# Gate and up weights of a mixture-of-experts layer read in runs of 8192 bytes instead of 2048

## The chip, the cores and the metric

The kernel runs on one core of one Trainium2 chip. The metric is the device time of one execution in microseconds (us), from launch to the last output; lower is better. TensorE is called PE in the rows, its weight loads PEld, VectorE DVE, ScalarE ACT, GpSimd POOL and SyncE SP.

## The reference

One decoder layer on 256 tokens of width 2048, all in float32: two groups of attention heads, an output projection, then a mixture of experts with a gated MLP, and a last norm.

```python
D_MODEL, SEQ, N_GROUPS, EXPERTS_PER_GROUP, N_EXPERTS, D_EXPERT = 2048, 256, 4, 4, 16, 512
for l in range(DEPTH):                       # DEPTH = 1
    h = rmsnorm(x, attn_norm_g[l])
    proj = h @ w_in[l]
    ...
    x = x + jnp.concatenate([fo, mo], axis=-1) @ w_out[l]
    x = x + hier_moe(rmsnorm(x, ffn_norm_g[l]), w_group_router[l], ..., w_gate[l], w_up[l], w_down[l])
return rmsnorm(x, final_norm_g)

def hier_moe(h, ...):                        # top-1 of 4 groups, then top-2 of its 4 experts
    ...
    hid = jax.nn.silu(jnp.einsum('td,edf->tef', t, w_gate)) * jnp.einsum('td,edf->tef', t, w_up)
    y = jnp.einsum('tef,efd->td', hid * combine[:, :, None], w_down)
```

`w_gate` and `w_up` are 16 x 2048 x 512 (67 MB each), `w_down` is 16 x 512 x 2048 (67 MB).

## The kernel before

The layer runs in three stages. The first, about 330 us, makes q, k and v for four groups of heads and the attention of each. The second, to about 408 us, is the output projection (16 slots of `w_out`), whose result is added to `x`, the tile of the residual stream: 128 tokens on the partitions, two halves, 2048 columns. The third is the mixture of experts: eight pairs of experts, one pair after the other.

**Weights in slots.** SyncE (SP) loads all weights in slots of 1 MiB: 128 partitions of 2048 float32. A slot of gate or up holds 512 of the 2048 rows of one expert's matrix, as four blocks of 128 rows: partition p holds rows p, 128 + p, 256 + p and 384 + p of the 512, each a run of 512 numbers (2048 bytes) in memory. A slot of down holds 128 rows of 2048 numbers, so each partition is one run of 8192 bytes. In the third stage 16 slots go round (6 of `early_a` and `early_b`, 6 of `ring`, 4 of `extra`), with four more for the first pair alone (`y_sum` twice, `gfin`, `y_slots`). A pair takes 24 slots: 8 of gate, 8 of up, 8 of down, of which the last two are loaded in halves. SP waits with slot j until slot j - 16 is used (`moe_used`, counted by TensorE).

**The order of TensorE in a pair** is written out in `pair`. `gather(c)` (c = 0 to 3) picks the up to 64 tokens of each of the two experts out of `x` and turns them at once: for each of four blocks of 128 columns of `x` and each half of the tokens, it loads those 128 columns as the weights and streams the 128 columns of `pickD` (a 0/1 choice times the norm's factor). VectorE multiplies the result with the norm's gain (`gT`) into `xeT`, of which block kd holds 128 of the 2048 inputs. Gathers 0 and 1 stand ahead of the first slot of gate, 2 and 3 after the first and second. Then come the products with gate (L1296), the scatter of the previous pair's result (L1308), the products with up (L1296), four transposes (L1319) and the products with down (L1329). The two experts use the two halves of the output's partitions. Each float32 product of a gather stands in the trace as two records, each with a weight load of its own.

**The router** works on `x` turned by `new_xT` in the output projection: 32 transposes of 128 columns of `x` (L1196, one record each), copied to `newT`, multiplied with the router's weights `wr` in `route`.

Both `xeT` and `newT` must have the 2048 inputs in the order in which the weights have them. Before, block kd holds inputs 128 kd to 128 kd + 127.

Of the kernel before, what the change touches and what calls it, by code (L numbers as in the profile page):

```python
# [28 lines left out]
P = 128  # L29
T = 256  # L30
HALF = T // P
D = 2048
KD = D // P
# [5 lines left out]
NE = 16  # L39
# [4 lines left out]
NG = 4  # L44
# [11 lines left out]
KPS = SLOT // 512  # L56
# [24 lines left out]
QUAD = 32  # L81


def small_table(i):

    r = np.arange(P)
    table = np.zeros((P, C_N), np.float32)

    def put(name, a):
        a = np.asarray(a).reshape(len(a), -1)  # L90
        table[:a.shape[0], COLS[name].start:COLS[name].start + a.shape[1]] = a

    put("ident", np.eye(P))
    put("tri", r[:, None] <= r[None, :])
    put("ones", np.ones((P, P)))
    put("strict", r[:, None] < r[None, :])
    put("add4", r[:, None] % QUAD == np.arange(NG + NE)[None, :])
    put("window", np.tile(np.arange(CAP), (P, 1)))
    put("ramp", np.tile([4, 3, 2, 1], (P, 1)))
    put("steps", np.tile([CAP, 2 * CAP, 3 * CAP], (P, 1)))  # L100
    gains = np.concatenate([i[n].reshape(-1) for n in ("attn_norm_g", "fox_out_norm_g", "moba_out_norm_g",
                                                       "ffn_norm_g")])
    put("gT", gains.reshape(3 * KD, P).T)
    put("wf", i["w_in"][0, :, 3 * D:].reshape(KD, P, FOX).transpose(1, 0, 2))
    routers = np.concatenate([i["w_group_router"][0], i["w_expert_router"][0].reshape(D, NE)], 1)
    put("wr", routers.reshape(KD, P, NG + NE).transpose(1, 0, 2))
    put("bf", np.tile(i["b_forget"], (P, HALF)))
    put("rb", np.tile(np.concatenate([i["b_group_router"].reshape(-1), i["b_expert_router"].reshape(-1)]), (P, HALF)))

    relT = np.zeros((BUCKETS + 1, HEADS), np.float32)  # L110
    relT[:BUCKETS, FOX:] = i["rel_bias"].T
    relT[BUCKETS] = 1.0
    put("relT", relT)

    dist = np.arange(-(P - 1), T)
    d = np.maximum(dist, 0)
    exact = BUCKETS // 2
    ratio = np.log(np.maximum(d, 1).astype(np.float32) / exact) / np.log(128 / exact)
    large = np.minimum(exact + (ratio * (BUCKETS - exact)).astype(np.int32), BUCKETS - 1)
    bucket = np.where(d < exact, d, large)  # L120
    onehot = np.zeros((BUCKETS + 1, 384), np.float32)
    onehot[bucket[dist >= 0], np.nonzero(dist >= 0)[0]] = 1.0
    onehot[BUCKETS, :dist.size][dist < 0] = NEG
    put("onehot", onehot)
    return table


def layer(nc, x_in, xT_in, small_in, w_in, w_out, w_gate, w_up, w_down, g_final, out):
    ctx = ExitStack()
    with ctx:  # L130
# [7 lines left out]
        def sb(name, shape, dt=F32, until=ctx):  # L138
            return until.enter_context(nc.sbuf_tensor(name, shape, dt))
# [16 lines left out]
        pickD = sb("pickD", [P, HALF, 2 * CAP])  # L156
# [15 lines left out]
        x = sb("x", [P, HALF, D])  # L172
# [12 lines left out]
        def of(name, rows_=P):  # L185
            return small[0:rows_, COLS[name]]

        ident, tri, ones, strict = of("ident"), of("tri"), of("ones"), of("strict")
        tri_ones = small[:, COLS["tri"].start:COLS["ones"].stop]
        window, ramp, gT = of("window"), of("ramp"), of("gT")  # L190
        wf, wr = of("wf"), of("wr")
# [79 lines left out]

        w_in_v = w_in.rearrange("o (j k p) n -> (o p) j k n", p=P, k=KPS)
        w_out_v = w_out.rearrange("o (j k p) n -> (o p) j k n", p=P, k=KPS)
        w_gate_v = w_gate.rearrange("o e (j k p) f -> p (o e) j k f", p=P, k=KPS)
        w_up_v = w_up.rearrange("o e (j k p) f -> p (o e) j k f", p=P, k=KPS)
        w_down_v = w_down.rearrange("o e (k p) d -> p (o e) k d", p=P)
        gT_cols = COLS["gT"].start

# [9 lines left out]
        def moe_slot(j, first=False):  # L288

            if first and MOE_RING <= j < MOE_RING + ONCE:
                s = j - MOE_RING
                return (y_sum[:, 0, :], y_sum[:, 1, :], gfin[:, :], y_slots)[s], once_in[s], 0
            turn, s = divmod(j if first and j < MOE_RING else j - ONCE, MOE_RING)


            if s < EARLY:
                to = early_a[:, s, :] if s < 4 else early_b[:, s - 4, :]  # L300
            elif s < EARLY + RING:
                to = ring[:, (SLOTS_IN + SLOTS_OUT + s - EARLY) % RING, :]
            else:
                to = extra[:, (0, 2, 1, 3)[s - EARLY - RING], :]
            return to, moe_in[s], turn

        def tokens_of(cols):
            return cols.rearrange("p (k t) -> p k t", k=2)
# [19 lines left out]
        def _(sp):  # L328
# [33 lines left out]
            def moe_operands(j, pair, j_in_pair, first):  # L362


                c, e = divmod(j_in_pair, 2)
                n = KD // KPS
                w, c = ((w_gate_v, c), (w_up_v, c - n), (w_down_v, c - 2 * n))[min(c // n, 2)]
                src = w[:, bass.ds(2 * pair + e, 1), c]
                dst, landed, _ = moe_slot(j, first)
                if w is w_down_v:  # L370
                    return dst, src.rearrange("p o d -> p (o d)"), landed
                return dst.rearrange("p (k f) -> p k f", k=KPS), src.rearrange("p o k f -> p (o k) f"), landed

            def moe_load(j, pair, j_in_pair, first=False):
                if j_in_pair < SLOTS_PAIR - 1:
                    dst, src, landed = moe_operands(j, pair, j_in_pair, first)
                    sp.dma_start(dst, src).then_inc(landed, 16)
                else:

                    two = [moe_operands(j - 1 + e, pair, j_in_pair - 1 + e, first) for e in range(2)]  # L380
                    for part in range(2):
                        cols = slice(part * HALF_SLOT, (part + 1) * HALF_SLOT)
                        for (dst, src, landed), late in zip(two, late_in):
                            sp.dma_start(dst[:, cols], src[:, cols]).then_inc(late if part else landed, 16)

            for i, (_, cb, j) in enumerate(OUT_ORDER):
                n = SLOTS_IN + i
# [648 lines left out]
        def _(pe):  # L1036
# [153 lines left out]
            def new_xT(cb):  # L1190
                for half in range(HALF):

                    pe.wait_ge(x_added, 2 * cb + (half + 1 if cb else 2))
                    for k in range(4 * cb, 4 * cb + 4):
                        at = k % 2 * T + half * P
                        last = nc.tensor.transpose(bank[XT_BANK[cb] + k % 4 // 2][:, at:at + P],  # L1196
                                                   x[:, half, k * P:(k + 1) * P], ident)
                        if half and k % 2:
                            last.then_inc(xt_full, 1)

# [6 lines left out]
            for i, (kind, cb, j) in enumerate(OUT_ORDER):  # L1207
                dst = OUT_BANKS[kind, cb]
# [24 lines left out]
                if i in (11, 13):  # L1233
                    new_xT((i - 11) // 2)
                if i in (12, 14):
                    route((i - 12) // 2)
                if i == 14:
                    new_xT(2)
            route(2)
            new_xT(3)  # L1240
            route(3).then_inc(parts_ready, 1)
            pe.wait_ge(parts_moved, 1)
# [11 lines left out]
            def pair(body, u, first=False):  # L1254
# [4 lines left out]
                def landed(j):  # L1259
                    to, loaded, turn = moe_slot(u * SLOTS_PAIR + j, first)  # L1260
                    pe.wait_ge(loaded, 16 * (turn + 1) + body * (16 * 2 * SLOTS_PAIR // MOE_RING))
                    return to

                def gather(c):

                    if c == 0:
                        pe.wait_ge(pickD_ready, q + 1)
                    if c == 2:
                        pe.wait_ge(y_moved_dve, FREE + 2 * q)
                    for k in range(4):  # L1270
                        for half in range(HALF):
                            kd = 4 * c + k
                            last = nc.tensor.matmul(bank[GATHER_BANKS[c]][:, k * P:(k + 1) * P],  # L1273
                                                    x[:, half, kd * P:(kd + 1) * P], pickD[:, half, :],
                                                    start=(half == 0), stop=(half == HALF - 1))
                    last.then_inc(g_full, 1)


                gather(0)
                for m in range(2):  # L1280
                    for j in range(KD // KPS):
# [11 lines left out]
                        for k in range(KPS):  # L1293
                            kd = KPS * j + k
# [7 lines left out]
                    if m == 0 and not at_once:  # L1302
                        pe.wait_ge(y_moved_act, FREE + 2 * q)
                        for n in range(8):
                            cb, half = divmod(n, HALF)
# [41 lines left out]
            for n in range(8):  # L1347
                half, cb = n // 4, n % 4
# [30 lines left out]
```

## Time and profile before

| | us |
|---|---|
| Time, median of 3 runs | 917.66 (917.26 to 918.43) |
| Span of the profiled execution, first to last instruction | 914.1 |
| Pairs of experts in the profiled execution, from 419 us to 896 us | 477 |

Of the profiled execution the trace gives the span alone, and the median lies 3.6 us above it. The page shows each engine's busy time and the span in 40 slices of 22.9 us; the views of the trace show single groups of instructions, waits and transfers. A record of TensorE is shown with its latency, so records that overlap are counted once in busy time, and the distance from one start to the next tells how fast they follow each other.

### The profile page before, as it was taken

Reading aid. Unit: us, or ns where it says so; the run is one execution under the profiler, and the core shown is the slowest. Engines: PE = TensorE matmul, PEld = TensorE weight load, DVE = VectorE, ACT = ScalarE, POOL = GpSimd, SP = SyncE. Lnnn points to the kernel's source line nnn. Section 1 sums busy time; section 2 is a strip of 40 time slices with the busy share of each in tenths; the row PEclk is TensorE's granted clock in tenths of the full one; section 3 lists DMA queues with packets and bytes.
Section 4 is the critical chain, followed back from the end, with each engine's and each line's share of the span. In section 5 each row is a group of like instructions: output and inputs, shape, how many; then the busy total and the mean of one; then the engine's idle time right before and its main releaser. Section 6 shows DMA issues by size and latency. Waiting matters only on the chain.

```text
span 914.1 us, 12566 instructions
## 1 busy us (share of the span) xinstructions
PE 872.6 (95%) x4836; PEld 557.8 (61%) x4836; DVE 350.1 (38%) x604; ACT 234.2 (26%) x362; POOL 39.7 (4%) x42
## 2 busy tenths in 40 slices
PE   6999999999999999997999999999999999999985
PEld 5998998998999888864344343353443533434322
DVE  6454765566556575634012213022130221221305
ACT  6544544544544464530020000000000000000003
POOL 1001130020002000000000000000000000000000
PEclk9999999999999999997999999999999999999998
DMA  9976556447445778765999999999999999999992
GB/s 339 392 250 206 186 177 231 145 140 260 151 156 193 248 242 308 278 224 210 331 388 408 381 386 411 390 387 414 387 394 407 387 402 400 387 410 392 387 413 111
DMA packets 116033, 281.29 MB, mean 308 GB/s; under 512 B 4736, under 2 KB 4896, under 8 KB 109472
## 3 DMA queue, kind: packets, MB, share of 16 engines
q1 hardware_dynamic: 114640, 275.56, 82.1%
q0 software_dynamic: 1216, 4.24, 1.4%
q10 hardware_dynamic: 144, 1.05, 0.3%
q8 instruction: 21, 0.34, 0.2%
q14 instruction: 12, 0.10, 0.0%
HBM read 278.69 MB, written 2.14 MB: 307 GB/s over the span
## 4 chain that ended last, share of the span: by engine, by line
PE 92%; DMA 3%; DVE 2%; ACT 1%; issue 1%; DVEq 0%; SPq 0%; ACTq 0%
PE bank L1296 24%; PE bank L1329 11%; PE bank L1273 7%; PE bank L1129 7%; PE bank L1131 7%; PE bank L1132 7%; PE bank L1044 6%; PE bank L1045 6%; PE bank L1046 6%; PE bank L1308 6%; DMA ring<-in_w_down 2%; PE bank L1093 1%; PE bank L1102 1%; DMA ring<-in_w_in 1%; PE bank L1110 1%
## 5 line engine op out<-in xcount | busy, mean ns | idle before, releaser
L688 DVE TENSOR_TENSOR w_lo<-ring,w_hi 128x1024 fp32r<-128x1024 f32 x128 | 164.2, 1286 | 116.9 <-ACT w_hi L462 116.8
L462 ACT ACTIVATE w_hi<-ring 128x1024 fp32r<-128x1024 f32 x128 | 133.7, 1057 | 124.1 <-PE bank L1046 80.7
L1129 PE MATMUL bank<-hT_hi,w_hi 128*128 128x256 f32 x512 | 148.0, 289 | 5.2 <-DVE w_lo L688 5.2
L1132 PE MATMUL bank<-hT_hi,w_lo 128*128 128x256 f32 x512 | 145.6, 284 | 0.0
L1131 PE MATMUL bank<-hT_lo,w_hi 128*128 128x256 f32 x512 | 145.6, 284 | 0.0
L1129 PEld LDWEIGHTS bank<-hT_hi,w_hi 128*128 128x128 f32 x512 | 99.1, 193 | 7.2 <-issue 6.9
L1131 PEld LDWEIGHTS bank<-hT_lo,w_hi 128*128 128x128 f32 x512 | 99.1, 194 | 0.2
L1132 PEld LDWEIGHTS bank<-hT_hi,w_lo 128*128 128x128 f32 x512 | 99.0, 193 | 0.0
L1296 PE MATMUL bank<-ring,heads_rows 128*64 128x512 f32 x384 | 85.1, 594 | 0.0
L1273 PEld LDWEIGHTS bank<-pickD,x 128*128 128x128 f32 x512 | 60.6, 196 | 20.4 <-issue 18.7
L1273 PE MATMUL bank<-pickD,x 128*128 128x128 f32 x512 | 65.3, 284 | 1.7 <-DVE pickD L938 1.7
L975 DVE TENSOR_TENSOR y_sum<-y_sum,bank 128x512 f32<-128x512 f32 x56 | 38.5, 687 | 57.8 <-PE bank L1308 57.8
L962 DVE TENSOR_TENSOR heads_rows<-bank,small 128x512 f32<-128x512 f32 x32 | 22.1, 691 | 100.3 <-PE bank L1273 100.3
L1296 PE MATMUL bank<-early_a,heads_rows 128*64 128x512 f32 x256 | 58.5, 609 | 0.9 <-DVE heads_rows L962 0.9
L1296 PEld LDWEIGHTS bank<-ring,heads_rows 128*64 128x64 f32 x384 | 26.7, 137 | 50.9 <-issue 49.9
L1296 PE MATMUL bank<-extra,heads_rows 128*64 128x512 f32 x256 | 57.3, 596 | 0.0
L987 DVE COPY heads_rows<-bank 128x512 f32<-128x512 f32 x16 | 11.1, 691 | 112.5 <-PE bank L1329 112.5
L1308 PE MATMUL bank<-heads_rows,pickWT 128*128 128x512 f32 x112 | 53.9, 618 | 0.0
L582 ACT ACTIVATE sg<-bank 128x512 f32<-128x512 f32 x8 | 4.8, 597 | 184.6 <-PE bank L1296 184.6
L1044 PE MATMUL bank<-w_hi,oT_hi 128*128 128x512 f32 x128 | 51.0, 398 | 0.3 <-DVE x L817 0.3
L1044 PE MATMUL bank<-w_hi,hT_hi 128*128 128x512 f32 x128 | 49.9, 390 | 0.0
L1046 PE MATMUL bank<-w_hi,oT_lo 128*128 128x512 f32 x128 | 49.9, 390 | 0.0
(194 smaller groups left out, 928.7 us busy)
## 6 DMA issues: line engine op xcount, KB each, us to landing
ring<-in_w_in SPq DMA_DIRECT2D x47, 1024.0 KB, 5.2
ring<-in_w_gate SPq DMA_DIRECT2D x26, 1024.0 KB, 14.0
ring<-in_w_up SPq DMA_DIRECT2D x22, 1024.0 KB, 14.2
extra<-in_w_up SPq DMA_DIRECT2D x20, 1024.0 KB, 14.2
ring<-in_w_out SPq DMA_DIRECT2D x16, 1024.0 KB, 5.2
early_a<-in_w_gate SPq DMA_DIRECT2D x16, 1024.0 KB, 14.0
early_a<-in_w_up SPq DMA_DIRECT2D x16, 1024.0 KB, 14.2
ring<-in_w_down SPq DMA_DIRECT2D x16, 1024.0 KB, 17.1
```

Source lines behind the costliest of these rows:

```text
L462: nc.scalar.activation(w_hi[:, n % SPLITS, :], ring[:, at, cols], ACT.Copy).then_inc(halves_hi, 1)
L688: ins = nc.vector.tensor_tensor(w_lo[:, n % SPLITS, :], ring[:, at, cols], w_hi[:, n % SPLITS, :].bitcast(F32), ALU.subtract)
L1044: nc.tensor.matmul(dst, hi, rhs_of(rhs[0]), start=first, stop=False)
L1045: nc.tensor.matmul(dst, hi, rhs_of(rhs[1]), start=False, stop=False)
L1046: return nc.tensor.matmul(dst, lo, rhs_of(rhs[0]), start=False, stop=last)
L1129: nc.tensor.matmul(to, hi, hT_hi[:, k, :], start=k == 0 and a % 2 == 0, stop=False, skip_group_check=True)
L1131: nc.tensor.matmul(to, hi, hT_lo[:, k, :], start=False, stop=False, skip_group_check=True)
L1132: last = nc.tensor.matmul(to, lo, hT_hi[:, k, :], start=False, stop=k == KD - 1, skip_group_check=True)
L1273: last = nc.tensor.matmul(bank[GATHER_BANKS[c]][:, k * P:(k + 1) * P], x[:, half, kd * P:(kd + 1) * P], pickD[:, half, :], start=(half == ...
L1296: last = nc.tensor.matmul(bank[m][e * CAP:(e + 1) * CAP, :], xeT[:, kd, e * CAP:(e + 1) * CAP], s[e][:, k * 512:(k + 1) * 512], start=(kd ...
L1308: nc.tensor.matmul(bank[7 - n % 2][:, :], pickWT[:, half * P:(half + 1) * P], y_slots[:, cb * 512:(cb + 1) * 512], start=True, stop=True). ...
L1329: last = nc.tensor.matmul(bank[2 + cb][e * CAP:(e + 1) * CAP, :], hidT[:, k, e * CAP:(e + 1) * CAP], s[e][:, cb * 512:(cb + 1) * 512], sta ...
```

## The change

Each slot of gate or up still holds the same 512 rows of the matrix. But partition p now holds rows 4p to 4p + 3 of them, which follow one another in memory: one run of 8192 bytes. Block k of a slot (512 of its 2048 columns) is then rows k, 4 + k, 8 + k, ... of the 512. So that the inputs match, `gather` and `new_xT` take every fourth column of `x`: 128 columns with a step of 4 float32 (16 bytes) instead of 128 neighbours (`row_of_runs`). The router's weights and the gains of the norm before the experts are laid out in that order by the host. Everything else stays: the instructions of all engines are the same, row for row and in the same order, with the same shapes of output; of SP's 192 loads of experts' weights the 128 of gate and up are now issued as 128 x 2048 where they were 128 x 4 x 512.

```diff
+def runs_of_rows(a):
+    return a.reshape(KD // KPS, P, KPS, -1).transpose(1, 0, 2, 3).reshape(P, KD, -1)
...
-    put("gT", gains.reshape(3 * KD, P).T)
+    put("gT", np.concatenate([gains.reshape(2 * KD, P).T, runs_of_rows(i["ffn_norm_g"].reshape(D, 1))[:, :, 0]], 1))
...
-    put("wr", routers.reshape(KD, P, NG + NE).transpose(1, 0, 2))
+    put("wr", runs_of_rows(routers))
...
-        w_gate_v = w_gate.rearrange("o e (j k p) f -> p (o e) j k f", p=P, k=KPS)
-        w_up_v = w_up.rearrange("o e (j k p) f -> p (o e) j k f", p=P, k=KPS)
+        w_gate_v = w_gate.rearrange("o e (j p k) f -> p (o e) j (k f)", p=P, k=KPS)
+        w_up_v = w_up.rearrange("o e (j p k) f -> p (o e) j (k f)", p=P, k=KPS)
...
+        def row_of_runs(half, kd):
+            c, k = divmod(kd, KPS)
+            return x[:, half, c * 512 + k:(c + 1) * 512:KPS]
...
-                return dst.rearrange("p (k f) -> p k f", k=KPS), src.rearrange("p o k f -> p (o k) f"), landed
+                return dst, src.rearrange("p o n -> p (o n)"), landed
...
                         last = nc.tensor.transpose(bank[XT_BANK[cb] + k % 4 // 2][:, at:at + P],
-                                                   x[:, half, k * P:(k + 1) * P], ident)
+                                                   row_of_runs(half, k), ident)
...
                             last = nc.tensor.matmul(bank[GATHER_BANKS[c]][:, k * P:(k + 1) * P],
-                                                    x[:, half, kd * P:(kd + 1) * P], pickD[:, half, :],
+                                                    row_of_runs(half, kd), pickD[:, half, :],
```

## Rows read from the trace of the kernel before

**Rows 1.** The page, parts 1 and 2: engines and slices of 22.9 us.
```profile
PE 872.6 (95%) x4836; PEld 557.8 (61%) x4836; DVE 350.1 (38%) x604; ACT 234.2 (26%) x362; POOL 39.7 (4%) x42
...
PE   6999999999999999997999999999999999999985
...
PEclk9999999999999999997999999999999999999998
...
GB/s 339 392 250 206 186 177 231 145 140 260 151 156 193 248 242 308 278 224 210 331 388 408 381 386 411 390 387 414 387 394 407 387 402 400 387 410 392 387 413 111
```

**Rows 2.** The page, part 4: the chain that ended last, by line.
```profile
PE bank L1296 24%; PE bank L1329 11%; PE bank L1273 7%; PE bank L1129 7%; PE bank L1131 7%; PE bank L1132 7%; PE bank L1044 6%; PE bank L1045 6%; PE bank L1046 6%; PE bank L1308 6%; DMA ring<-in_w_down 2%; PE bank L1093 1%; PE bank L1102 1%; DMA ring<-in_w_in 1%; PE bank L1110 1%
```

**Rows 3.** Timeline of PE over one pair: start, length, line.
```profile
639.85 0.66 PE L1319 MATMUL bank<-small,hid 128*128 128x128 f32 x4 [0.82 <-DVE hid L980]
...
655.08 3.84 PE L1273 MATMUL bank<-pickD,x 128*128 128x128 f32 x32
658.85 3.65 PE L1296 MATMUL bank<-extra,heads_rows 128*64 128x512 f32 x16
662.44 2.05 PE L1273 MATMUL bank<-pickD,x 128*128 128x128 f32 x16
...
668.00 2.05 PE L1273 MATMUL bank<-pickD,x 128*128 128x128 f32 x16
669.98 7.09 PE L1296 MATMUL bank<-early_a,heads_rows 128*64 128x512 f32 x32
677.00 7.70 PE L1308 MATMUL bank<-heads_rows,pickWT 128*128 128x512 f32 x16
...
699.62 0.55 PE L1319 MATMUL bank<-small,hid 128*128 128x128 f32 x3 [0.82 <-DVE hid L980]
```

**Rows 4.** Waits, whole span: us in total, times, longest.
```profile
PE bank L1329 <- DMA ring<-in_w_down: 1.3, 1, 1.3
```

**Rows 5.** Lines by form, weight loads: busy us, mean ns.
```profile
L1273 PEld LDWEIGHTS bank<-pickD,x 128*128 128x128 f32 x512 | 60.6, 196 | 20.4 <-issue 18.7 <-DVE pickD L938 1.8
L1296 PEld LDWEIGHTS bank<-ring,heads_rows 128*64 128x64 f32 x384 | 26.7, 137 | 50.9 <-issue 49.9
...
L1196 PEld LDWEIGHTS bank<-small,x 128*128 128x128 f32 x32 | 3.6, 140 | 1.7 <-DVE x L817 1.0 <-issue 0.4
...
L1065 PEld LDWEIGHTS bank<-xT,small 128*32 128x32 f32 x32 | 0.9, 109 | 0.6
```

**Rows 6.** Lines by form, products of the same lines.
```profile
L1273 PE MATMUL bank<-pickD,x 128*128 128x128 f32 x512 | 65.3, 284 | 1.7 <-DVE pickD L938 1.7
...
L1196 PE MATMUL bank<-small,x 128*128 128x128 f32 x32 | 4.5, 278 | 0.3 <-DVE x L817 0.3
```

**Rows 7.** Timeline of PEld, a gather of 32 records.
```profile
655.08 3.65 PEld L1273 LDWEIGHTS bank<-pickD,x 128*128 128x128 f32 x32 [0.81 <-issue]
```

**Rows 8.** Windows, PE and PEld, clock after the POOL column.
```profile
419.00:423.00 4.00, 3.79 (x16) 3.49 (x16) 1.56 (x11) 0.00 (x0) 0.00 (x0) 0.50 0.06 23
```

**Rows 9.** Timeline of PE, the first two gathers of pair 0.
```profile
419.02 3.79 PE L1273 MATMUL bank<-pickD,x 128*128 128x128 f32 x16 [1.67 <-DVE pickD L938]
...
428.99 3.84 PE L1273 MATMUL bank<-pickD,x 128*128 128x128 f32 x32
```

**Rows 10.** Timeline of PEld, the gather at 419 us.
```profile
419.02 3.49 PEld L1273 LDWEIGHTS bank<-pickD,x 128*128 128x128 f32 x16 [1.78 <-DVE pickD L938]
```

**Rows 11.** Tile x, its weight loads in gathers: shortest, median, longest.
```profile
L1273 PEld LDWEIGHTS bank<-pickD,x x512: 186/192/338, 419.0 to 849.0; 128*128 128x128 f32 x171
```

**Rows 12.** Timeline of PE, a group of transposes in the projection.
```profile
380.97 1.04 PE L1196 MATMUL bank<-small,x 128*128 128x128 f32 x8
381.76 0.48 PE L1044 MATMUL bank<-w_hi,oT_hi 128*128 128x512 f32 x1
```

**Rows 13.** DMA, 656 to 671 us, runs of 2048 bytes.
```profile
DMA packets 2921, 5.80 MB, mean 387 GB/s; under 512 B 88, under 2 KB 88, under 8 KB 2921
```

**Rows 14.** DMA, 622 to 634 us, mostly runs of 8192 bytes.
```profile
DMA packets 719, 5.02 MB, mean 418 GB/s; under 512 B 76, under 2 KB 76, under 8 KB 139
```

More of the change, by code:

```diff
@@ L100, in small_table @@
     put("steps", np.tile([CAP, 2 * CAP, 3 * CAP], (P, 1)))
-    gains = np.concatenate([i[n].reshape(-1) for n in ("attn_norm_g", "fox_out_norm_g", "moba_out_norm_g",
-                                                       "ffn_norm_g")])
-    put("gT", gains.reshape(3 * KD, P).T)
+    gains = np.concatenate([i[n].reshape(-1) for n in ("attn_norm_g", "fox_out_norm_g", "moba_out_norm_g")])
+    put("gT", np.concatenate([gains.reshape(2 * KD, P).T, runs_of_rows(i["ffn_norm_g"].reshape(D, 1))[:, :, 0]], 1))
     put("wf", i["w_in"][0, :, 3 * D:].reshape(KD, P, FOX).transpose(1, 0, 2))
     routers = np.concatenate([i["w_group_router"][0], i["w_expert_router"][0].reshape(D, NE)], 1)
-    put("wr", routers.reshape(KD, P, NG + NE).transpose(1, 0, 2))
+    put("wr", runs_of_rows(routers))
     put("bf", np.tile(i["b_forget"], (P, HALF)))
@@ L369, in moe_operands @@
                 dst, landed, _ = moe_slot(j, first)
-                if w is w_down_v:
-                    return dst, src.rearrange("p o d -> p (o d)"), landed
-                return dst.rearrange("p (k f) -> p k f", k=KPS), src.rearrange("p o k f -> p (o k) f"), landed
+                return dst, src.rearrange("p o n -> p (o n)"), landed
             def moe_load(j, pair, j_in_pair, first=False):
```

## The prediction

> **What bounds the kernel now.** I read the page first: TensorE is busy 872.6 of 914.1 us, and all but four of its 40 slices stand at 9 [rows 1]; the chain that ended last is almost all TensorE, with the experts' products (L1296, L1329, L1308) and the gathers (L1273, 7%) as its third stage [rows 2]. The DMA rate of the same slices is near 400 GB/s from slice 21 on [rows 1], so the third stage has two candidates, and the page alone does not separate them. The timeline does. One pair of experts runs from 639.85 to 699.62 us, 59.8 us, with no gap but those around L1319, which wait for VectorE and ScalarE [rows 3]. In all of the third stage TensorE waits once for a transfer, 1.3 us, in the last pair [rows 4].
>
> The transfers are nevertheless behind. A stretch with gate and up slots alone moves 387 GB/s [rows 13]; a stretch with almost only down slots moves 418 GB/s [rows 14]. A pair needs 16 slots of the first kind and 8 of the second, of 1.049 MB each: 16.8 MB / 387 = 43.4 us and 8.4 MB / 418 = 20.1 us, together 63.5 us against TensorE's 59.8. Each pair eats 3.7 us of a lead that was built before the stage began, and the wait of 1.3 us is where the lead ends. So TensorE sets the time, and the transfers come to it only at the very end.
>
> **The change, part by part.**
>
> *The transfers.* The slots of gate and up take the form that down has: 128 runs of 8192 bytes, neighbours in memory. The nearest row is that of down, 418 GB/s [rows 14]. A slot then takes 2.51 us instead of 2.71, a pair 24 x 2.51 = 60.2 us instead of 63.5. On the path this is worth the one wait, 1.3 us [rows 4], and nothing more: everywhere else the slots lie ready when TensorE reaches them. Bounds: 0 (if the rate does not rise) and 1.3 us.
>
> *The gathers.* This is the edit that costs. Of the operands of L1273 it is the weights, `x`, that get the step of 16 bytes; the streamed `pickD` keeps its form. First, is there cover? Loads of 32, 64 and 128 columns take 109, 137 and 196 ns [rows 5]: 28 ns for 32 columns more, 59 for 64 more, so about 0.9 ns a column and 80 ns fixed. 128 columns are then about 112 ns of reading. In a gather of 32 records the loads start (3.65 - 0.20) / 31 = 111 ns apart [rows 7], and the products (3.84 - 0.28) / 31 = 115 ns [rows 3, 6]. The load path is thus full: its loads follow each other as fast as 128 columns can be read, and only 4 ns a record are spare. Whatever a strided column costs more, TensorE pays.
>
> How much more is shown by no row, as every operand of TensorE is contiguous here. The lower bound is 0. From above, the nearest row is the first gather, whose loads go half as fast: the granted clock is 0.50 there, the lower level of 1.2 GHz [rows 8], and TensorE had waited for the router just before [rows 9]. There 16 products take 3.79 us, against 2.05 us for 16 at full clock [rows 3, 9], and the loads start (3.49 - 0.34) / 15 = 210 ns apart [rows 10], 0.34 us being the longest load of the line [rows 11]. Against the 2.05 us of a fast gather, with 0.28 us for the last record [rows 6], (2.05 - 0.28) / 15 = 118 ns, that is 92 ns a record.
>
> Why take the half rate, and not 0? A second row reads the very same tile: the transposes L1196 load 128 columns of `x` in 140 ns [rows 5], some 60 ns above the fixed part, or four neighbours in 1.9 ns. If the tile is handed over in pieces of four float32, a piece comes each 1.9 ns at the fastest that TensorE is seen to read weights. With a step of four every column needs a piece of its own, and a column costs up to 1.9 ns instead of 0.9: twice as much. Both ways give the same size: 92 ns a record (low clock), or about 110 (another 128 x 0.87). I take the middle, 101 ns, times 512 records = 51.7 us (47 and 56 us by the two ways).
>
> The Trainium skill, page "Advanced Engine Details and Errata", section on SBUF cachelines, has a rule for this: lines of 16 bytes, full performance only with at least two hits on a line, a penalty when each access goes to another line. By the rule a step of 16 bytes is the first that pays; by rows 5 alone (a load costs by its columns) it would be free. No row here shows the penalty itself. "Vector Engine (DVE) Microarchitecture Reference", section 5.2, measures 1.71 to 1.76 ns a column for single words that hop, on VectorE; at that price 128 columns would be 224 ns, a sum some 6 us above mine.
>
> *The transposes.* `new_xT` has 32 records. They start (1.04 - 0.27) / 7 = 110 ns apart [rows 6, 12], set by the product. At 1.9 ns a column their loads need up to 243 ns, hence at most 3.5 to 4 us more in all; at 0.9 ns a column they would still hide behind the product. Three of the four groups stand between products of the projection, with TensorE busy on both sides [rows 12], and the last is on the router's chain, so nothing hides them. I take 3.4 us, bounds 0 and 4.
>
> *Around them.* Longer gathers hide nothing, since no wait inside a pair ends on a transfer: the two waits at L1319 come after the up products and stay [rows 3]. VectorE only waits longer for each gather; its work after one (0.7 us) is the same. SP's waits move with TensorE. A pair of 59.8 + 64 x 0.101 = 66.3 us is then longer than its transfers, old form (63.5) or new (60.2), so what they gain has no use left beyond the 1.3 us.
>
> *The sum.* 51.7 + 3.4 - 1.3 = 53.8 us. On the span: 914.1 + 53.8 = 967.9. The median of the runs lies 3.6 us above the profiled span, so 971.5, rounded to 972 us.
>
> **The rivals.**
>
> *The load does not mind the step.* The load costs 0.9 ns a column whether neighbours or not; the piece of 16 bytes may come faster than the columns are taken in. For it: L1196 shows that the same tile can be read twice as fast as L1273 takes it [rows 5], so there may be a factor of two to hide exactly this; that two is what the step needs. Against it: that row shows a piece of four each 1.9 ns, not one each 0.9. The price: gathers and transposes unchanged, the wait of 1.3 us gone: 917.7 - 1.3 = 916.4 us, not slower. It decides from the point at which a single column is served within 0.9 ns. The skill's page "TensorE: Matmul & The Clock Gate", section on LDWEIGHTS, says the same in its way: the load's time goes with the number of columns.
>
> *The loads lose their overlap as well.* Now two loads are under way at once, as each lasts 196 ns and they start 111 ns apart [rows 5, 7]. If a slow load lets no other begin, a record costs its whole length, 80 + 2 x 112 = 304 ns instead of 115: 189 x 544 = 103 us, less 1.3: 1019 us. For it speaks no row; the gather at low clock keeps its overlap [rows 10].
>
> *Half way.* Only some columns pay, for instance because reading ahead of the load absorbs a part. 50 ns a record would be 544 x 0.05 - 1.3 = 26 us: 944 us.
>
> **How the numbers follow.** The half rate 0.62 (its own range 963 to 983), no cost 0.22, half way 0.08, lost overlap 0.08. As no cost has more than 2 in 10, the range must reach it: 915 to 985 holds the first three, 0.92 before what each case may miss by, and leaves out the lost overlap. A measurement of this kernel tells about 0.2% (1.8 us) from no change. The no-cost case lies at -1.3 us, inside that, so its 0.22 divide into 0.16 same and 0.06 faster; all the others are slower, 0.78.
>
> **What would show each step.** In the changed profile the weight loads of L1273 should last about 300 ns instead of 196 and start some 215 ns apart, a gather of 16 take about 3.7 us instead of 2.05, and a pair about 66 us; the load of L1196 should rise from 140 ns towards 240. The packets should fall by 49,000, all stretches of gate and up should stand near 418 GB/s, and the DMA share of a slice should fall as SP waits longer for TensorE. The wait on `ring<-in_w_down` in the last pair should be gone. The forecast is wrong if L1273's loads keep their 196 ns (the first rival), if they start as far apart as they are long (the second), or if the granted clock falls during the slower gathers, in which TensorE streams only half of the time: the products behind a gather would then start at low clock too, which no term here holds.

## The result and the profile after

| | median, us | ratio to before, 95% interval |
|---|---|---|
| before | 917.46 (914.46 to 918.43, 4 runs) | |
| changed | 974.78 (973.52 to 976.29, 4 runs) | 1.0635 [1.0616, 1.0654] |

The change costs 57 us. The forecast was 972, with a range of 915 to 985. The profiled execution of the changed kernel took 973.52 us with a span of 971.7, 57.6 us more than the span before. Its page, parts 1 and 2; lines have moved down by 8 (L1273 is now L1281):

```profile
PE 931.4 (96%) x4836; PEld 618.0 (64%) x4836; DVE 350.2 (36%) x604; ACT 234.5 (24%) x362; POOL 39.8 (4%) x42
...
PEclk9999999999999999979999999999999999999998
DMA  9966565475466777648978998989979989989802
GB/s 340 390 225 206 173 218 173 150 238 173 132 194 219 277 279 283 241 193 314 411 296 334 423 366 342 422 334 373 415 290 425 397 306 425 371 336 422 347 38 87
```

The busy times of TensorE and of its loads grow by 59 and 60 us, while VectorE's and ScalarE's do not move [rows 1]. In the third stage, from slice 20 on, the DMA rate was steady near 400 before and now swings between 290 and 425 GB/s: the transfers have become faster, and they pause. The chain that ended last has one line that has nearly doubled, L1281 with 13% where L1273 had 7% [rows 2]:

```profile
PE bank L1304 23%; PE bank L1281 13%; PE bank L1337 11%; PE bank L1137 6%; PE bank L1139 6%; PE bank L1140 6%; PE bank L1052 6%; PE bank L1054 6%; PE bank L1053 6%; PE bank L1316 5%; PE bank L1101 1%; PE bank L1110 1%; DMA ring<-in_w_in 1%; DVE hid L988 1%; PE bank L1327 1%
```

The gathers and the transposes by line and form, loads and products (busy us, mean ns of a record):

```profile
L1281 PEld LDWEIGHTS bank<-pickD,x 128*128 128x128 f32 x512 | 121.3, 328 | 20.4 <-issue 18.7 <-DVE pickD L946 1.8
L1204 PEld LDWEIGHTS bank<-small,x 128*128 128x128 f32 x32 | 4.4, 208 | 1.4 <-DVE x L825 0.8 <-issue 0.4
```
```profile
L1281 PE MATMUL bank<-pickD,x 128*128 128x128 f32 x512 | 126.0, 403 | 1.7 <-DVE pickD L946 1.7
L1204 PE MATMUL bank<-small,x 128*128 128x128 f32 x32 | 4.9, 292 | 0.3 <-DVE x L825 0.3
```

A load of a gather lasts 328 ns, 196 before [rows 5], and all gathers 126.0 us, 65.3 before [rows 6]: 60.7 us more. The transposes grow by 0.4 us. One pair in the timeline of PE, and the loads of one gather of 32 in that of PEld:

```profile
683.36 7.74 PE L1281 MATMUL bank<-pickD,x 128*128 128x128 f32 x32
691.02 3.65 PE L1304 MATMUL bank<-extra,heads_rows 128*64 128x512 f32 x16
694.60 4.00 PE L1281 MATMUL bank<-pickD,x 128*128 128x128 f32 x16
698.53 3.65 PE L1304 MATMUL bank<-extra,heads_rows 128*64 128x512 f32 x16
702.12 4.00 PE L1281 MATMUL bank<-pickD,x 128*128 128x128 f32 x16
706.05 7.09 PE L1304 MATMUL bank<-early_a,heads_rows 128*64 128x512 f32 x32
...
735.69 0.66 PE L1327 MATMUL bank<-small,hid 128*128 128x128 f32 x4 [0.82 <-DVE hid L988]
...
803.24 0.66 PE L1327 MATMUL bank<-small,hid 128*128 128x128 f32 x4 [0.82 <-DVE hid L988]
```
```profile
683.35 7.54 PEld L1281 LDWEIGHTS bank<-pickD,x 128*128 128x128 f32 x32 [0.81 <-issue]
```

The products between the gathers take what they took [rows 3]; a pair lasts 803.24 - 735.69 = 67.55 us instead of 59.77. The whole difference lies in the pair's 64 records of gathers: 7.74 + 4.00 + 4.00 against 3.84 + 2.05 + 2.05. The loads start (7.54 - 0.33) / 31 = 233 ns apart, 111 before [rows 7]. The transfers of the same kernel in 470 to 476 us, gate and up slots alone:

```profile
DMA packets 354, 2.53 MB, mean 422 GB/s; under 512 B 45, under 2 KB 45, under 8 KB 45
```

SP's waits for slots that TensorE must free, first before and then changed:

```profile
SPq L377 <- PE bank L1296: 119.7, 39, 17.9
...
SPq L377 <- PE bank L1329: 24.9, 13, 4.9
```
```profile
SPq L385 <- PE bank L1304: 296.2, 52, 16.5
...
SPq L385 <- PE bank L1337: 86.4, 26, 12.0
```

Runs of 8192 bytes move at 422 GB/s where those of 2048 moved at 387 [rows 13]. SP waits some 380 us for TensorE to free slots, 145 before. TensorE waits for no slot of the third stage any more. Its down products of the last pair, the place of the one wait before, follow each other without a gap (before, then changed):

```profile
880.27 3.65 PE L1329 MATMUL bank<-early_b,hidT 128*64 128x512 f32 x16 [0.69 <-ACT hidT L584]
883.97 3.65 PE L1329 MATMUL bank<-ring,hidT 128*64 128x512 f32 x16
888.94 7.09 PE L1329 MATMUL bank<-ring,hidT 128*64 128x512 f32 x32 [1.32 <-DMA ring<-in_w_down]
895.96 7.13 PE L1354 MATMUL bank<-heads_rows,pickWT 128*128 128x512 f32 x16
```
```profile
939.68 3.65 PE L1337 MATMUL bank<-early_b,hidT 128*64 128x512 f32 x16 [0.69 <-ACT hidT L592]
943.17 10.47 PE L1337 MATMUL bank<-ring,hidT 128*64 128x512 f32 x48
953.57 7.13 PE L1362 MATMUL bank<-heads_rows,pickWT 128*128 128x512 f32 x16
```

From start to start, down products and all, that is 895.96 - 880.27 = 15.69 us before and 953.57 - 939.68 = 13.89 us now: the wait, shown as 1.3 us of idle time after the last result, had cost 1.8 us.

### The profile page after: what moved, and what is told of

Read it like the earlier page. It is cut to its first block, busy times and chain, and to the rows that moved or that the text cites. A ratio compares the mean times of both kernels' runs of the same rounds, so it can differ in the third digit from the quotient of the medians.

```text
span 971.7 us, 12566 instructions
## 1 busy us (share of the span) xinstructions
PE 931.4 (96%) x4836; PEld 618.0 (64%) x4836; DVE 350.2 (36%) x604; ACT 234.5 (24%) x362; POOL 39.8 (4%) x42
## 4 chain that ended last, share of the span: by engine, by line
PE 94%; DVE 2%; ACT 1%; issue 1%; DMA 1%; DVEq 0%; SPq 0%; ACTq 0%
PE bank L1304 23%; PE bank L1281 13%; PE bank L1337 11%; PE bank L1137 6%; PE bank L1139 6%; PE bank L1140 6%; PE bank L1052 6%; PE bank L1054 6%; PE bank L1053 6%; PE bank L1316 5%; PE bank L1101 1%; PE bank L1110 1%; DMA ring<-in_w_in 1%; DVE hid L988 1%; PE bank L1327 1%
## 5 line engine op out<-in xcount | busy, mean ns | idle before, releaser
L1281 PEld LDWEIGHTS bank<-pickD,x 128*128 128x128 f32 x512 | 121.3, 328 | 20.4 <-issue 18.7
L1281 PE MATMUL bank<-pickD,x 128*128 128x128 f32 x512 | 126.0, 403 | 1.7 <-DVE pickD L946 1.7
```

## The experiments

The first four separate the two halves of the change and look for a form that keeps its transfers without its price. All four were timed beside the kernel before, with 916.86 us as its median (913.83 to 918.67, 29 runs).

**Runs alone.** The new views of `w_gate` and `w_up` in the kernel before, with the form in which SP issues their loads (not shown), nothing else:

```diff
-        w_gate_v = w_gate.rearrange("o e (j k p) f -> p (o e) j k f", p=P, k=KPS)
+        w_gate_v = w_gate.rearrange("o e (j p k) f -> p (o e) j (k f)", p=P, k=KPS)
```

> Only the transfers are changed: gate and up slots in runs of 8192 bytes, while gathers, transposes, router weights and gains stay as before (so gate and up are multiplied with inputs in another order). Theory (the loss is the step of 16 bytes alone): 1.3 us less than before, about 916.2, within 0.2% of it; the weight loads of the gathers stay at 192 ns, gate and up stretches rise from 387 to about 420 GB/s, and no wait of TensorE on ring<-in_w_down is left. Rival (the new form of the transfers itself slows TensorE or the slots): over 930.

Measured: 914.15 us, ratio 0.9967 [0.9954, 0.9981]. The loads of the gathers, shortest, median and longest:

```profile
L1271 PEld LDWEIGHTS bank<-pickD,x x512: 186/192/338, 420.0 to 850.5; 128*128 128x128 f32 x171
```

From 460 to 860 us its transfers run at 416 GB/s, above 400 but for one dip of some 20 us, and TensorE waits for no slot:

```profile
DMA packets 24585, 166.49 MB, mean 416 GB/s; under 512 B 2734, under 2 KB 2734, under 8 KB 5806
```

So the transfers' new form does no harm; alone it is faster by 0.33%, 1.7 to 4.2 us. That is 2 us below the expected 916.2. The wait was worth more than its 1.3 us of idle time: in this run's trace too the last pair goes from its first down product to the scatter in 13.88 us instead of 15.69, 1.8 us less, which the interval holds. Whether the timed runs gained more than this is not shown.

**Steps alone.** The changed kernel with the old views (of `w_up` and of the loads too):

```diff
-        w_gate_v = w_gate.rearrange("o e (j p k) f -> p (o e) j (k f)", p=P, k=KPS)
+        w_gate_v = w_gate.rearrange("o e (j k p) f -> p (o e) j k f", p=P, k=KPS)
```

> Only the steps: gathers and transposes take every fourth column of x, router weights and gains in that order, but gate and up slots are loaded in runs of 2048 bytes as before (so their rows are in another order than the inputs). Theory: the whole loss, 974.8 us or within 1 us of it, since a pair of 67 us is longer than its 63.5 us of transfers even in the old form; no wait on a transfer in the third stage. Rival (the slower transfers come back on the path once TensorE is slow, or part of the loss was theirs): 3 us or more away from the changed kernel.

Measured: 974.11 us, ratio 1.0632 [1.0608, 1.0655]: the whole loss, as in the changed kernel (1.0635), and within the 1 us expected. Its gathers:

```profile
L1283 PE MATMUL bank<-pickD,x 128*128 128x128 f32 x512 | 126.0, 403 | 1.7 <-DVE pickD L948 1.7
L1283 PEld LDWEIGHTS bank<-pickD,x 128*128 128x128 f32 x512 | 121.3, 328 | 20.4 <-issue 18.7 <-DVE pickD L948 1.8
```

The wait for the last transfer is gone here too, though the transfers keep their runs of 2048 bytes: a pair of 67.5 us gives them time for what takes 63.5.

**Runs of 4096 bytes.** Two rows to a run, a step of two (gains, router's weights and loads follow, not shown):

```diff
-        w_gate_v = w_gate.rearrange("o e (j p k) f -> p (o e) j (k f)", p=P, k=KPS)
+        w_gate_v = w_gate.rearrange("o e (j a p k) f -> p (o e) j a (k f)", p=P, k=2, a=2)
...
-            c, k = divmod(kd, KPS)
-            return x[:, half, c * 512 + k:(c + 1) * 512:KPS]
+            c, k = divmod(kd, 2)
+            return x[:, half, c * 256 + k:(c + 1) * 256:2]
```

> A partition of a gate or up slot holds two runs of 4096 bytes (rows 2p and 2p + 1 of each 256), so that gathers and transposes of x step by 2 float32, 8 bytes; router and gains follow. Two columns lie in 16 bytes. Theory (what counts is how many columns a line of 16 bytes gives, two are enough): weight loads of the gathers stay at 192 ns, about 916 us. Rival A (only neighbouring words go at full rate, any step costs): loads of 329 ns, about 974 us. Rival B (the cost grows with the step): loads near 240 ns, 935 to 950 us.

Measured: 917.24 us, ratio 1.0012 [0.9997, 1.0027], no change that can be told. Gathers and transposes by tile:

```profile
L1283 PEld LDWEIGHTS bank<-pickD,x x512: 192/196/331, 419.3 to 850.5; 128*128 128x128 f32 x171
...
L1206 PEld LDWEIGHTS bank<-small,x x32: 195/209/216, 380.5 to 409.1; 128*128 128x128 f32 x32
```

The gathers' loads take 196 ns, 4 more than with neighbours, and all gathers 68.3 us, 3.0 more; that is about what the transfers gain. Two columns in 16 bytes are nearly enough, neighbouring words are not needed, and both rivals (329 ns, or near 240) fall. The transposes go otherwise: the median of their loads is 209 ns here and 210 with a step of four, against 140 with neighbours.

**x in the order of the runs.** The changed kernel, with the order moved out of the loads: `x` is handed over with its columns in the runs' order, so that gathers and transposes read neighbours again. VectorE's additions read PSUM with the step instead, and ScalarE puts the order right when it copies `x` to `y_sum`.

```diff
-            c, k = divmod(kd, KPS)
-            return x[:, half, c * 512 + k:(c + 1) * 512:KPS]
+            return x[:, half, kd * P:(kd + 1) * P]
...
+                    by_k = part.rearrange("p (k n) -> p k n", k=KPS)
-                        out=part, in0=bank[OUT_BANKS[kind, cb] + h][:, :], scalar=rs[:, 1 + kind, h:h + 1], in1=part,
-                        op0=ALU.mult, op1=ALU.add)
+                        out=by_k, in0=bank[OUT_BANKS[kind, cb] + h][:, :].rearrange("p (n k) -> p k n", k=KPS),
+                        scalar=rs[:, 1 + kind, h:h + 1], in1=by_k, op0=ALU.mult, op1=ALU.add)
...
-        "x": i["x"],
+        "x": i["x"].reshape(1, T, KD // KPS, P, KPS).transpose(0, 1, 2, 4, 3).reshape(1, T, D),
```

> The changed kernel, but x itself is kept in the order of the runs: the host hands x over with its columns in that order, the projection's 16 additions on VectorE read PSUM with a step of 4, and ScalarE puts the order right when it copies x to y_sum (2 instructions). Gathers and transposes are contiguous again, with runs of 8192 bytes. Theory: gathers back at 192 ns a load, the wait on the last transfer gone, and at most 0 to 1.5 us for slower additions ahead of the router: 916 to 918 us, the same as before. Rival (something else in the changed kernel costs): over 925.

Measured: 914.28 us, ratio 0.9977 [0.9964, 0.9991]. This version is faster than both kernels: than the kernel before by 0.8 to 3.3 us (0.23%), 2 us below the 916 to 918 us expected, and than the changed one by 6%. As with the runs alone, the wait in the last pair had been priced too low. Gathers, additions and the copy:

```profile
L1283 PE MATMUL bank<-pickD,x 128*128 128x128 f32 x512 | 65.3, 284 | 1.7 <-DVE pickD L948 1.7
...
L827 DVE SCALAR_TENSOR_TENSOR x<-bank,rs,x 128x512 f32<-128x512 f32 x16 | 11.2, 744 | 4.9 <-PE bank L1056 4.8 <-DVE rs L690 0.2
L601 ACT ACTIVATE y_sum<-x 128x2048 f32<-128x2048 f32 x2 | 7.5, 3822 | 1.6 <-PE bank L1339 1.6
```

The additions cost the same with a step of 16 bytes in PSUM (744 ns; in the changed kernel 740 to 752); the copies on ScalarE, which write neighbours and read each of them 512 bytes from the last, take twice as long (3822 ns against 1902), but nobody waits for them.

**Four more steps.** To find what the price goes by, one execution each of the kernel before with another step in the gathers alone (the kernel before took 918.01 us beside it). The gathers then pick columns that are not those of the weights, so these four kernels compute something else with the same instructions. The edit of the first:

```diff
+        def spread(half, kd):
+            c, k = divmod(kd, KPS)
+            return x[:, half, c * 384 + k:c * 384 + k + 3 * (P - 1) + 1:3]
...
-                                                    x[:, half, kd * P:(kd + 1) * P], pickD[:, half, :],
+                                                    spread(half, kd), pickD[:, half, :],
```

> As before, but the gathers alone take x with a step of 3 float32 (12 bytes), so the columns picked are not those of the weights; transfers, transposes and router as before. Theory (a line of 16 bytes costs about 1.9 ns and gives as many columns as lie in it): 128 columns lie in 96 lines, so the weight loads last near 265 ns (192 + 70) and the gathers take near 95 us. Rival A (a step under 16 bytes is free): 192 to 200 ns, 65 to 68 us. Rival B (any step over two words costs in full): 329 ns, 126 us.

> As before, but the gathers alone take x with a step of 5 float32 (20 bytes), no power of two. Theory: 329 ns a load and 126 us of gathers, since no two columns share a line of 16 bytes. Rival (the price of the step of 4 comes from hitting the same place of the memory again and again, as a power of two does): loads near 192 to 250 ns.

> As before, but the gathers alone take x with a step of 8 float32 (32 bytes). Theory (one line for each column, however far apart): loads of 329 ns and gathers of 126 us, as with a step of 4. Rival (the price grows with the distance, or falls as other parts of the memory are hit): more than 20 ns away from 329.

> As before, but the gathers alone take x with a step of 16 float32 (64 bytes). Theory: again 329 ns a load and 126 us of gathers. Rival (distance counts): more than 20 ns away from it.

The loads with steps of 3, 5, 8 and 16, and the loads of a gather of 32 with a step of 3 in the timeline:

```profile
L1278 PEld LDWEIGHTS bank<-pickD,x x512: 251/262/330, 419.3 to 880.6; 128*128 128x128 f32 x171
```
```profile
L1277 PEld LDWEIGHTS bank<-pickD,x x512: 295/316/321, 419.9 to 905.1; 128*128 128x128 f32 x171
```
```profile
L1278 PEld LDWEIGHTS bank<-pickD,x x512: 312/335/340, 419.2 to 910.4; 128*128 128x128 f32 x171
```
```profile
L1277 PEld LDWEIGHTS bank<-pickD,x x512: 291/311/316, 419.4 to 902.2; 128*128 128x128 f32 x171
```
```profile
670.61 5.68 PEld L1278 LDWEIGHTS bank<-pickD,x 128*128 128x128 f32 x32 [0.81 <-issue]
```

Beside the other three forms, each distance from start to start is worked out as above from a gather of 32. The fifth column has the same distance in the first gather (16 records), which every kernel starts at the lower level of the clock. The times for steps of 3, 5, 8 and 16 are of single executions, the others medians.

| step, float32 | 16-byte lines for 128 columns | load, median ns | from start to start, ns | the same at the low clock, ns | all gathers, us | time, us |
|---|---|---|---|---|---|---|
| 1 (before) | 32 | 192 | 111 | 210 | 65.3 | 916.86 |
| 2 | 64 | 196 | 118 | 211 | 68.3 | 917.24 |
| 3 | 96 | 262 | 175 | 211 | 96.7 | 945.84 |
| 4 (changed) | 128 | 329 | 233 | 232 | 126.0 | 974.78 |
| 5 | 128 | 316 | 222 | 220 | 120.1 | 970.31 |
| 8 | 128 | 335 | 237 | 239 | 128.4 | 975.63 |
| 16 | 128 | 311 | 218 | 218 | 118.2 | 967.46 |

For steps of 3 and 4, 175 / 96 and 233 / 128 are both 1.82 ns a line; for a step of 2 the 64 lines give 64 x 1.82 = 116 ns, just above the 111 ns that 128 columns take anyway, and 118 are measured. So, for steps of up to four, the load takes the longer of two times: 0.87 ns a column, or 1.82 ns a line of 16 bytes. A step of 3 was expected at 265 ns and measured at 262, and the two rivals there fall. Beyond four there is still one line to a column, and the loads stay within the 20 ns of 329 that were allowed, the distance within 7% of that of four. So neither the distance in memory nor the power of two makes the price (the rival for a step of 5 had 192 to 250 ns, and 316 were measured). It is not the same for all, though (1.70 to 1.85 ns a line), and what makes a step of 5 or 16 a little cheaper stays open.

The first gather tests the two times once more. These are its loads and its window in the changed kernel (granted clock 0.50, DMA share 0.03), and its products with a step of 3:

```profile
419.52 3.81 PEld L1281 LDWEIGHTS bank<-pickD,x 128*128 128x128 f32 x16 [1.77 <-DVE pickD L946]
```
```profile
419.00:423.00 4.00, 3.48 (x15) 3.48 (x16) 1.97 (x13) 0.00 (x0) 0.00 (x0) 0.50 0.03 12
```
```profile
419.27 3.79 PE L1278 MATMUL bank<-pickD,x 128*128 128x128 f32 x16 [1.67 <-DVE pickD L943]
```

With steps of four and more the loads start as far apart at half the clock as at the full one, (3.81 - 0.33) / 15 = 232 ns against 233. With steps of 1, 2 and 3 they start 210 or 211 ns apart there, whatever the lines: at this clock the columns take longer than up to 96 lines (96 x 1.82 = 175 ns). So the price of a column goes with TensorE's granted clock and the price of a line does not. The transfers are not its cause either, as almost none ran in this window.

## Why the prediction came out as it did

**What bounds the kernel: right.** TensorE sets the time, and the transfers came to the path at one place, in the last pair. Faster transfers alone gave 2.7 us between the medians, and runs of 2048 bytes under the longer gathers cost nothing that the runs can tell.

**The gathers: right in kind, 9 us too small.** The step was to cost 101 ns a record, 51.7 us; it cost 60.7. The term was a middle of two ways: 92 ns from the gather at low clock, and 110 from twice 0.87 ns a column. The measured distance is 233 ns against 111, so 122 ns a record, or 512 x 122 = 62.5 us, less what the first gather saves, which is at low clock in both kernels (4.10 us now, 3.79 before [rows 9]). The 92 ns also set the distance of loads (210) against that of products (118); loads against loads, 210 - 111, gives 99. The better row had been named and then given half of the weight: four neighbours in 1.9 ns at L1196, read as the price of one line, gives 243 ns, 10 above the measured 233. The gather at low clock was slow for another reason. Its 210 ns are those of the columns at half the clock, while the 233 ns of the lines are the same at both clocks; that the two lie so near each other was luck. There was no cover, as forecast: what the load lost, TensorE lost.

**The transposes: wrong.** They were to cost 3.4 us and cost 0.4. The same reading, a piece of 16 bytes each 1.9 ns whoever reads it, gave their load up to 243 ns above its fixed part. It lasts 208 ns in all on average, 68 more than before, and stays mostly hidden behind the products. The piece is therefore no fixed price for every reader: the step adds 68 ns to the load of a transpose and 132 to that of a product, and the transpose pays already at a step of two. Why the two kinds of load differ stays open. That the row of one kind of load gave nearly the right price for the other was luck in part.

**The wait for the last transfer: right in place, 0.5 us too small.** The wait is gone in the changed kernel and with either half of the change. It was priced at its 1.3 us of idle time, but from start to start it had cost 1.8 us. In the timed runs the runs of 8192 bytes alone gave 1.7 to 4.2 us.

**The sum: close, as the errors offset.** On the spans, 60.7 + 0.4 - 1.8 = 59.3, and 1.8 us less in the first 16 products on `early_a` (below): 57.5 us, beside 57.6 measured. The forecast had 51.7 + 3.4 - 1.3 = 53.8. The gathers' term was 9 us short, the transposes' 3 us over. That the forecast time came within 3 us of the measured one is thus better than its terms were.

Of the signs named, the loads (328 ns, 233 apart), the gather of 16 (4.00 us), the pair (67.55 us), the packets (49,152 fewer) and the rate of gate and up (422 GB/s) came. The granted clock did not fall in the slower gathers: after the dip at the start of the third stage the PEclk row stands at 9 up to the last slice, and the products between the gathers keep their 3.65 us.

The first rival, that the load does not mind the step, falls by the loads of L1281; the trace had spoken for it only in that another kind of load reads the tile faster. The second, lost overlap, falls by the distance of 233 ns between loads that last 329. Half way is what a step of three does (945.84 us), but not the step of four.

The rule of the Trainium skill, page "Advanced Engine Details and Errata", section on SBUF cachelines (lines of 16 bytes, at least two hits on a line), is what the table shows for the loads of products. The prediction read it as if a step of 16 bytes were the first to pay. A step of 12 bytes, with half of the columns alone on their line, pays half of it already (175 ns). For the loads of transposes a step of two, with two columns on each line, is slow too (209 ns against 140). The rule of the Trainium skill, page "TensorE: Matmul & The Clock Gate", section on LDWEIGHTS, time by the number of columns, holds here for product loads whose 128 columns lie in 32 lines and nearly in 64 (111 and 118 ns), and no longer in 96 or 128 (175 and 233).

## What to carry to other kernels

A layout change moves a cost from one reader of the data to another: look for the reader that has spare time, and count the 16-byte lines that the reader on the path must open. Here 128 transfers gained 35 GB/s, for which TensorE had waited once, 1.8 us, and 496 weight loads with 4 ns to spare paid 122 ns each. The same layout was cheap where the reordering fell on VectorE's reads of PSUM (no cost) and on two copies of ScalarE (2 us each, hidden), and a step of two with runs of 4096 bytes cost 3 us in the gathers, about what its transfers gained.

## What the runs showed that was not expected

The granted clock rises at a different moment in each execution. The 16 products on `early_a` behind the first gather took 5.40 us before and 3.65 us in the changed kernel:

```profile
423.66 5.40 PE L1296 MATMUL bank<-early_a,heads_rows 128*64 128x512 f32 x16 [0.85 <-DVE heads_rows L962]
```
```profile
424.47 3.65 PE L1304 MATMUL bank<-early_a,heads_rows 128*64 128x512 f32 x16 [0.85 <-DVE heads_rows L970]
```

In the profiled executions of the eight experiments they took 5.89, 5.38, 3.65, 5.37, 5.49, 5.86, 3.65 and 5.39 us, in the order told above, and the values do not follow the length of the gather ahead (3.65 stands behind a step of 2, of 4 and of 8). Single runs of one kernel lie up to 5 us apart, of which these 2 us are probably a part, and one execution cannot tell a change of 0.2%.
